# PSUM banks of an attention loop dealt out again: three for scores and one for sums

### What is the reference?

```python
def diff_attn_prompt(qa, ka, va, lam):
    ...
    def block(args):
        q_blk, bi = args
        s = jnp.einsum('bqhcd,bkhcd->bhcqk', q_blk, ka).astype(jnp.float32) * scale
        q_chunk = (bi * Q_BLOCK + jnp.arange(Q_BLOCK)) // CHUNK
        mask = k_chunk[None, :] <= q_chunk[:, None]
        p = jax.nn.softmax(jnp.where(mask, s, -jnp.inf), axis=-1)
        a = p[:, :, 0] - lam * p[:, :, 1]
        return jnp.einsum('bhqk,bkhe->bqhe', a.astype(va.dtype), va)
```

### What was edited?

From the second head on, units take three banks of scores (0, 1, 2) in turn in place of two, and all tasks use one bank of sums (3) in place of banks 2 and 3 in turn. The first head keeps two and one, since bank 2 turns x there. The first use of bank 2 for scores waits until the last of x is copied out of it. The order of instructions on each engine stays.

```diff
-for _g in range(NUNIT):
-    SBANK.append(_g % 2)
-    SPREV.append(_last.get(_g % 2))
-    _last[_g % 2] = _g
+for _g, (_t, _u) in enumerate(UNIT):
+    _b = _g % 2 if _t.slot <= 16 else _g % 3
+    SBANK.append(_b)
+    SPREV.append(_last.get(_b))
+    _last[_b] = _g
 OBANK, OPREV = [], []
 _last = {}
 for _t in TASKS:
-    _b = 3 if _t.slot <= 16 or _t.slot >= NSTEP else 2 + _t.index % 2
+    _b = 3
     OBANK.append(_b)
     OPREV.append(_last.get(_b))
     _last[_b] = _t.index
...
-    pS = [bank(b) for b in range(2)]
+    pS = [bank(b) for b in range(3)]
...
             if SPREV[gu] is not None:
                 for v in pt_done.due("pe", SPREV[gu]): pe.wait_ge(pt_done.h, v)
+            elif SBANK[gu] == 2:
+                for v in placed(NX - 1).due("pe", NX - 1): pe.wait_ge(placed(NX - 1).h, v)
```

### What does the profiler show before the change?

One profiled execution on the slowest core, in us unless ns is written; L12 is line 12 of the kernel. 1 busy time (PEld: TensorE's weight loads), 2 busy tenths in 40 slices (PEclk: granted clock), 3 DMA queues, 4 the chain that ended last, 5 costly groups with the idle time before them and its releaser, 6 DMA issues.

```text
span 2145.2 us, 57050 instructions; the slowest of 8 cores (2134.3 to 2145.2 us)
## 1 busy us (share of the span) xinstructions
PE 1988.6 (93%) x16484; PEld 1253.9 (58%) x16768; DVE 1257.7 (59%) x3514; ACT 1151.9 (54%) x2435; POOL 914.0 (43%) x1561
## 2 busy tenths in 40 slices
PE   2778999999999999999999999999699999999987
PEld 1455667766766766766776776765344444444443
DVE  2676667667657667657658658654425244254465
ACT  2567766766776776776776785762610101101233
POOL 3765566566557557557557547530400000000010
PEclk9999999999999999999999999999699999999999
DMA  8964365255344445436427326440261321221012
GB/s 189 204 155 132 72 111 117 60 103 112 82 96 107 86 82 121 94 64 137 89 52 146 79 60 144 118 146 2 50 110 20 53 37 30 35 35 20 11 75 83
DMA packets 127949, 188.62 MB, mean 88 GB/s; under 512 B 13088, under 2 KB 84000, under 8 KB 127136
## 3 DMA queue, kind: packets, MB, share of 16 engines
q0 software_dynamic: 35872, 73.54, 22.6%
q1 hardware_dynamic: 91776, 111.43, 17.6%
HBM read 226.21 MB, written 32.24 MB: 120 GB/s over the span
## 4 chain that ended last, share of the span: by engine, by line
PE 81%; issue 5%; DVE 5%; ACT 4%; DMA 3%; POOL 1%; SPq 1%; DVEq 0%; ACTq 0%; POOLq 0%
PE psum L730 15%; PE psum L625 12%; PE psum L573 11%; PE psum L473 9%; PE psum L464 9%; PE psum L455 8%; PE psum L745 6%; PE psum L495 2%; DMA xt<-x_oth 1%; DMA xt<-x_own 1%; DVE x L1304 1%; PE psum L774 1%; DVE tz L1329 1%; ACT tz L991 1%; ACT PT L892 1%
## 5 line engine op out<-in xcount | busy, mean ns | idle before, releaser
L892 ACT ACTIVATE PT<-psum 128x512 bf16<-128x512 f32 x1152 | 685.0, 602 | 380.9 <-PE psum L573 267.0
L625 PE MATMUL psum<-Vx,PT 128*128 128x129 bf16 x4352 | 419.6, 220 | 32.0 <-ACT PT L892 14.8
L625 PEld LDWEIGHTS psum<-Vx,PT 128*128 128x128 bf16 x4352 | 324.8, 98 | 172.9 <-issue 36.6
L573 PE MATMUL psum<-QTz,KT 128*128 128x256 bf16 x2176 | 415.0, 272 | 6.0 <-ACT PT L892 2.5
L464 PE MATMUL psum<-W,hTo 128*128 128x512 bf16 x960 | 312.0, 384 | 27.8 <-POOL Vx L1509 23.0
L730 PE MATMUL psum<-h2T,Wgu 128*128 128x512 bf16 (+1 forms) x1728 | 325.7, 347 | 3.5 <-issue 1.6
L473 PE MATMUL psum<-W,hTo 128*128 128x512 bf16 x1000 | 309.7, 381 | 2.5
L455 PE MATMUL psum<-W,hTt 128*128 128x448 bf16 x1024 | 294.5, 352 | 0.0
L978 ACT ACTIVATE sg<-psum 128x512 bf16<-128x512 f32 (+1 forms) x110 | 58.6, 533 | 404.6 <-PE psum L730 402.8
L730 PEld LDWEIGHTS psum<-h2T,Wgu 128*128 128x128 bf16 x1760 | 158.6, 98 | 171.6 <-issue 5.1
L573 PEld LDWEIGHTS psum<-QTz,KT 128*128 128x128 bf16 x2176 | 186.3, 97 | 108.0 <-issue 22.4
(11 more groups left out here) (184 smaller groups left out, 3322.0 us busy)
## 6 DMA issues: line engine op xcount, KB each, us to landing
hTt<-hT_scr SPq DMA_DIRECT2D x112, 256.0 KB, 4.6
cs<-c_cs SPq DMA_DIRECT2D x136, 144.0 KB, 4.4
W<-w_in POOLq DMA_DIRECT2D x32, 512.0 KB, 16.2
KcT<-ckT POOLq DMA_DIRECT2D x32, 512.0 KB, 8.3
Vc<-cv POOLq DMA_DIRECT2D x32, 512.0 KB, 11.7
Wgu<-w_gu POOLq DMA_DIRECT2D x22, 512.0 KB, 6.5
xt<-x_own SPq DMA_DIRECT2D x17, 512.0 KB, 6.9
v_own<-zc SPq DMA_DIRECT2D x136, 64.0 KB, 1.8
```

Source lines behind the costliest of these rows:

```text
L573: ins = pe.matmul(ps[:, c * 256:(c + 1) * 256], lhsT=KT[:, place, c, :], rhs=QTz[st.n % 2][:, :, :].rearrange("p m q -> p (m q)"), start=T ...
L625: ins = pe.matmul(po[:, m * 129:(m + 1) * 129], lhsT=p_[:, c * 256 + m * 128:c * 256 + (m + 1) * 128], rhs=V[:, place, c, 0:129], start=(u ...
L892: ins = act.activation(out=p_[:, :], in_=ps, func=AF.Exp, scale=0.125)
```

### How fast was the old version?

| what | value |
|---|---|
| time, median of 3 | 2144.97 us (lowest 2143.74) |
| profiled execution, its own time | 2146.95 us |
| its span, slowest core (others from 2134.3) | 2145.2 us |
| TensorE matmuls, busy | 1988.6 us (93%) |
| the same from 500 to 1000 us | 490.93 us of 500, granted clock 1.00 |
| VectorE, from 500 to 1000 us | 338.01 us |
| ScalarE, from 500 to 1000 us | 357.34 us |
| GpSimd, from 500 to 1000 us | 302.28 us |
| chain that ended last | PE 81%, issue 5%, DVE 5%, ACT 4% |

### Faster or slower?

Run time went up by 5.3%.

The changed kernel takes 2258.67 us (median of 4, 2255.85 to 2259.2) against 2145.88 us: ratio 1.0526, 95% interval 1.0506 to 1.0547. It is 112.8 us slower. Some executions of any of these kernels fall into a slower state of the chip; the medians given here are over all runs, a slow one among them (as for the kernel before) shifts them by under 1 us, and the ratios leave it out.

A forecast was written before the change was run, and what follows sets the result against it. The prediction took TensorE, with its fixed program order, to bound the kernel from the second head until the last projections. It summed 2145 + 74 (waits at borders, seven heads) - 3 (third bank of scores) = 2216 us, between 2188 and 2252.

The forecast's parts named there:

- the mechanism, TensorE waiting for the one bank of sums: At every border between two tasks, the next task's first weighted sum waits until VectorE empties the one bank; 74 us.
- the sum: Whole kernel: 2145 us before, plus 74 us for seven heads, less 3 us for the scores, gives 2216 us.
- The cost of one ordinary border, about 0.9 us: One border in the trace before: next first weighted matmul at 1198.20, bank empty at 1199.11, so about 0.9 us lost.
- The mean taken for a paying border, 0.75 us: Heads after the first: 14 of 20 borders a head cost 0.75 us each.
- 10.5 us for fourteen borders: Each head after the first: the 14 borders that are not free cost about 10.5 us together.
- Borders in tasks of four units or fewer are free: Six or so of 20 borders a head, in short tasks with over 1.5 us between weighted sums, cost nothing.
- The first head as a measure, discounted: First head, already with one bank, waits 16.2 us in 14 waits; less taken for others, as VectorE has extra x work there.
- The third bank of scores, 2 to 4 us: Score matmuls from 290 to 1620 us wait 2.4 us in 8 waits for the exponential; gain 2 to 4 us.

### Why the kernel became slower, and where the prediction was wrong

The forecast was 2216 us, between 2188 and 2252, slower by 71 us. The kernel took 2258.67 us, slower by 112.8 us. The direction and the mechanism, TensorE waiting for the one bank of sums, were right. The size was not, because borders that the sum took as free were not.

**The main cause.** Every attention task now starts its sums in the bank that the task before used, so TensorE's first weighted sum waits until VectorE's chain of five steps has emptied it. After the change TensorE waits 97.3 us for this in heads two to eight, in 105 waits; before, 2.0 us in 2. With one bank of sums and the old two banks of scores the kernel takes 2265.92 us, so the loss comes with the bank of sums alone. With the changed kernel's banks but TensorE's first weighted sum of a task placed some 1.3 us later in its order, it takes 2192.82 us: 65.9 us are latency that only the fixed order left unfilled. The Trainium skill says in "Perfetto Trace Analysis", section Matmuls, that independent groups of matmuls should rotate through PSUM banks, so that emptying one overlaps the next group; this case agrees, with a kernel 5.6% slower where only the rotation of the sums was given up.

**The cost of one ordinary border, about 0.9 us: near, but low.** The prediction read it from the trace before, at a border of the seventh head (next sum at 1198.20, bank empty at 1199.11). After the change this very border is 1.18 us longer (10.50 us from first sum to first sum, 9.32 before), and the same border of the third head 0.88 us. The reading stopped at the end of VectorE's last step and left out the 0.25 us until TensorE follows.

**The mean taken for a paying border, 0.75 us: close for the recorded wait, without the overlap.** The seven waits behind the one-unit task make 19.6 of the 97.3 us; the other 98 waits are 0.79 us each. To each comes about 0.17 us of matmul overlap that is lost where TensorE runs empty, for which the sum had no term. Against that, the longest tasks give some time back. All told, the twelve borders a head behind tasks of five units or more cost 8.7 us, where the sum had 10.5 us for fourteen borders. The miss does not lie there.

**"Borders in tasks of four units or fewer are free": wrong, the step that failed.** It took VectorE to be done some 1.5 us after a task's last sum everywhere, and put these borders at nothing. They cost 8.2 us a head, almost half of the loss: 2.9 us behind the one-unit task and 1.85 us by the clock after it, 0.9, 0.9 and 0.6 us behind those of two, three and four units, and 1.0 us together behind the stream tasks. Five borders a head do come free of waits, those behind the sixteen-unit, the five-unit and three of the stream tasks. But where the short prompt tasks end, VectorE isn't at hand when the sums are ready. Behind the one-unit task it starts 3.1 us after the sum, since keys and gates stand before it in its program; that wait is 2.8 us in each head. Behind the tasks of two and three units it starts 2.2 and about 1.4 us after the sum, as here behind the two-unit task, whose last sum ends at 1048.51:

```profile
1048.12 0.39 PE L628 MATMUL psum<-Vx,PT 128*128 128x129 bf16 x4
...
1050.70 0.14 DVE L1022 TENSOR_SCALAR U<-psum 128x1 f32<-128x1 f32 x1
...
1052.07 0.39 PE L628 MATMUL psum<-Vx,PT 128*128 128x129 bf16 x4 [0.74 <-DVE U L1028]
```

The trace before could have told: there VectorE emptied the one-unit task at 968.09, 3.07 us after the sum ended at 965.02, while the next task's first sum started at 966.57.

```profile
964.63 0.39 PE L625 MATMUL psum<-Vx,PT 128*128 128x129 bf16 x4
...
966.57 0.19 PE L634 MATMUL psum<-Pown,Vs 128*128 128x64 bf16 x1
...
968.09 0.16 DVE L1019 TENSOR_SCALAR U<-psum 128x1 f32<-128x1 f32 x1
...
968.89 0.35 DVE L1025 SCALAR_TENSOR_TENSOR U<-psum,r2l,U 128x128 f32<-128x128 f32 x1
```

These rows of the kernel before are the border in full: the bank is empty at 969.24, 2.67 us after the next task wanted it.

**The clock behind that border: not foreseen.** At the 2.8 us wait TensorE's granted clock falls to 1.2 GHz in six of seven heads on the slowest core, and the next 3.3 us run at 0.54: four projections take 1.90 in place of 1.03 us. The stretches behind the border are 11 us longer for the six drops. With VectorE emptying this one task ahead of keys and gates the kernel takes 2237.33 us: the wait falls by 1.8 us to 0.98, and the clock stays at 1.00. So the one border is 21.3 of the 112.8 us, about half of it by the wait and half by the clock on that core. On the other seven cores, with three or four drops at some 1.65 us, the clock's part is 5 to 7 us. The wait alone does not decide it: of equal waits of 2.8 us some bring a drop and some don't, and what tells them apart stays open. The Trainium skill, "TensorE: Matmul & The Clock Gate", section "HAM oscillation — how this bites in real kernels", describes a wait that recurs in every turn of a loop and leaves the work behind it at the lower clock; the drops here agree in that they come behind the same wait of the loop, but not in every turn.

**The first head as a measure, discounted: the discount was too large.** The prediction saw 16.2 us of waits in the first head, which had one bank already, and took 10.5 us for the others, because VectorE has extra work on x there. The recorded waits of the others turned out at 13.9 us a head, so a discount of 2.3 us was right and 5.7 us were taken, with no rows to size it. The heads grew by 16.7 us each (166.7 to 183.5 us), so that seven heads at 16.2 us, 113 us, would have met the measured loss. That agreement is chance: lost overlap, clock and what is given back make up the difference.

**The third bank of scores, 2 to 4 us: the right order, somewhat small.** The score matmuls' 2.4 us of waits in these heads did vanish. With two banks of scores and one of sums the kernel was about 7 us slower than with three. The stretches of the longest tasks make 5 to 6 us of it, 12.47 against 12.00 us and 13.81 against 13.47 us in each head; the clock, which fell more often there on most cores, can have added some.

**The sum.** A head of the slowest core has 13.9 us of recorded waits, 15 x 0.17 = 2.6 us of overlap lost and 1.8 us by the clock: 18.3 us. The longest tasks give some of it back: from the first sum of the 14-unit task to that of the 15-unit task the time is unchanged (12.00 us) though 1.0 us is waited in it (overlap counted), and the next stretch is 0.36 us longer in place of 1.0. With 1.6 us less, 16.7 us a head remain, as measured. Six such heads are 100 us; the last, in which the clock stays up and whose last borders had one bank before too, adds 13 us. That the third bank of scores gives this back is shown for half of it, the 0.8 us a head above; the rest wasn't tried alone.

**What stays partly open.** With the whole bank copied out first and freed after 0.56 us the kernel took 2228.56 us, 30 us better where 68 were expected. Waits behind prompt tasks fell by 60 us, but 24 us of new ones came behind the stream tasks and 6 us at VectorE's mixT copy, where VectorE is now the late one. Behind stream tasks it came about as late in the kernel before, without the copy, so most of this is its order. How much the copy's own time adds wasn't taken apart.

### What carries over to other kernels?

Before a ring of two buffers is cut to one, list for every border when the consumer really begins to empty the old one, not how long emptying takes: its place in the consumer's fixed order can make 1.5 us into 4.3 us. A stretch of the same kernel that already runs as the change would have it is the best estimate there is; discount it only by a number. A wait on TensorE cost its record plus the overlap lost (0.17 us here), and the one of 2.8 us also cost the clock behind it in some heads, so the longest wait is worth removing first.

### What did the runs show of the hardware?

On the slowest core TensorE's granted clock fell at a recorded wait of 2.8 to 2.9 us in six of seven heads, on the other seven cores in three or four of seven, and on no core elsewhere in the same heads. A drop there lasted 3.4 us, once 6.8 us, and made the work behind it some 1.65 us longer. With VectorE emptying the bank by one copy that wait was 2.2 to 2.6 us, and the clock fell in one to three of the seven heads; with the first sums placed later it was 1.6 to 1.8 us, and the clock fell once in all eight cores' heads; with the one task emptied sooner it was 0.87 to 1.15 us, and the clock never fell.

VectorE's first step mostly began 0.31 or 0.32 us after the end of TensorE's last matmul where it was waiting for it, and TensorE began 0.25 us after the end of VectorE's last step at most prompt borders, 0.15 us where a stream task follows. So 0.56 us of an ordinary handoff of 1.7 us lie between the engines' records, outside VectorE's five steps.
